# One hybrid encoder layer on eight cores: value, gate and branch products interleaved with the attention heads

## The chip, the cores and the metric

The kernel runs on the 8 cores of one Trainium2 chip, one launch for the whole step. The time is that of the device in microseconds (us), of the slowest core. Most of the work is float32 products made of "r" halves: an operand is split into a high half, rounded to what TensorE multiplies in its fast float32 form (fp32r), and a low half, the rest; hi x hi, hi x lo and lo x hi are added in PSUM.

## What is computed

One layer on 1024 prompt positions (one stream) and 16 new positions for each of 8 running streams: a half-step feed-forward block, a token mixer, a second half-step feed-forward block and a last norm. The change touches the mixer alone. Cut to what matters:

```python
h = modulate(rms_norm(x, p['norm']), mod[:, 3], mod[:, 4])
xr, gr, q, k, v, fl, ga, gb = jnp.split(h @ p['w_in'], IN_SPLITS, axis=-1)
xc, new_buf = causal_conv(xr, conv_buf, p['conv_w'], p['conv_b'])
y_rnn, h_last = rg_lru(xc, h0, p['rg_wa'], p['rg_ba'], p['rg_wx'], p['rg_bx'], p['rg_lam'])
a_out = jax.nn.gelu(gr) * y_rnn
logf = jax.nn.log_sigmoid(fl.astype(jnp.float32) + p['b_fgt'].astype(jnp.float32))
att = attend(q.reshape(heads), k, v, logf).reshape(bsz, t, ATT_W)
z = jax.nn.sigmoid(ga) * (a_out @ p['w_br_rnn']) + jax.nn.sigmoid(gb) * (att @ p['w_br_att'])
x = x + (1 + mod[:, 5][:, None, :]) * (z @ p['w_out'])
```

D_MODEL is 1024, there are 16 heads of 64. `attend` is causal attention with a forget gate for the prompt (16 heads over 1024 keys); for the samples it runs over a cache of 1024 positions and 16 new ones.

## The kernel before

**Who owns what.** Each core computes keys, values and the recurrent branch for all 1040 columns (1024 prompt positions and its 16 sample positions), since they are needed whole, but queries, gates, branches and the output for its own 144 columns (128 prompt rows and 16 sample positions). So a weight block of 1024 rows x 256 columns (1 MB) is used in one of two ways: for values, 9 jobs (`m` = 0 to 8, the last of 16 rows) of 24 products 128x256; in the *own* form (`mm_own`, L376 to L383), two column tiles of 8 steps each, 288 and 144 columns wide, for queries, gates and branches. The halves of the 144 columns lie side by side and are added behind (`own_sum` L386, or `own_tmp` L1021 on ScalarE and a sum at L1148).

**Weights.** `load_w` (L339, SyncE's queue) brings a raw block into one of 2 buffers `w_raw` (6 from the last branch blocks on); ScalarE rounds it into `w_hi` (`split_w_hi`, L353), GpSimd or VectorE subtracts the low half `w_lo` (`split_w_lo`, L362), as the table `LO_ENGINE` says: value blocks 1 to 3 on VectorE, value block 0, all gate blocks and most others on GpSimd. There are 3 buffers for the halves.

**Order.** The stages stand one behind another on every engine, written out by hand:
- the projections, from about 894 us: 16 blocks xr, gr, k, q by four, beside them the recurrence (sigmoids L1090, decay L1098 to L1101 on ScalarE; L1205 to L1223 with the scan L1218 on VectorE), then four times a value block, a ga block and a gb block (ga, gb: the two merging gates). The last recurrence tile falls into the first value block. Values leave through `st` (L1039) and `v_ctx`, a scratch in HBM (L1042, ScalarE's queue); queries are stored once (L1288, SyncE's queue);
- the recurrent branch `brr` (4 own blocks on `aout`, L380), multiplied by its gate at L1517;
- the samples' attention in two groups: scores against the cache (L1319, L1322), exponent (L1420), transposes (L1341), values (L1354), output (L1360); the first heads stand among them;
- 16 heads in pairs: keys come back (L1546, 2 x 256 KB for a head), are rounded (`round_key`, L1558, ScalarE) and get their rest (`key_rest`, L1563, GpSimd); scores (L1595 to L1597) into two banks, minimum (L1694, VectorE), exponent (L1663, ScalarE), transposes (L1605), `pT_hi` (L1658, ScalarE), `pT_lo` (L1697, VectorE), products with the values (L1621), a transpose for each pair (L1630) and `att` (L1674 high, L1688 low). Values come by pairs as `vf` and are split in the core (L1572 ScalarE, L1577 GpSimd);
- late: the attention branch `bra` (4 own blocks on `att`), gated at L1772 and L1774, `z` (L1743, L1769), the output blocks (on `z`), squares and their sum (L1749, L573); then the second feed-forward block, whose sample half multiplies raw float32 weights with the small `h_s` (L1825).

The lines of weights and products that the prediction speaks of:

```python
    def load_w(eng, b):
        n, use, before = RAW_SLOT[b]
        if before >= 0:
            raw_free(eng, before)
...
        eng.dma_start(w_raw[n][:], a["w_blocks"][b]).then_inc(sem(f"w_loaded{n}"), 16)
```

Of the kernel before, what the change touches and what calls it, by code (L numbers as in the profile page):

```python
# [17 lines left out]
F32 = mybir.dt.float32  # L18
# [41 lines left out]
B_LATE = B_PROJ + len(PROJ_BLOCKS)  # L60
# [3 lines left out]

B_DEEP = B_LATE + 8
RAW_RING, HALF_RING = 2, 3
RAW_DEEP, HALF_DEEP = 6, 4


def ring_slots(ring, deep):  # L70

    last, uses, slots = [-1] * deep, [0] * deep, []
    for b in range(N_BLOCKS):
        n = min(range(ring if b < B_DEEP else deep), key=lambda m: last[m])
        slots.append((n, uses[n], last[n]))
        last[n], uses[n] = b, uses[n] + 1
    return slots


RAW_SLOT, HALF_SLOT = ring_slots(RAW_RING, RAW_DEEP), ring_slots(HALF_RING, HALF_DEEP)  # L80

LO_ENGINE = ["vector" if b >= B_FFN2 or b >= B_DEEP and b % 2 == 0 or b in (B_LATE, B_LATE + 1, B_LATE + 4) or
             B_PROJ <= b < B_LATE and PROJ_BLOCKS[b - B_PROJ] in (("v", 1), ("v", 2), ("v", 3)) else "gpsimd"
             for b in range(N_BLOCKS)]
# [4 lines left out]
for _n, (_kind, _i) in enumerate(PROJ_BLOCKS):  # L89
    if _kind == "v":  # L90
        _jobs = [(m, 0) for m in range(9)]
    elif _kind == "xr" and _i == 0:
# [31 lines left out]
def program(nc, ctx, a, o):  # L124
# [26 lines left out]
    lam_t = [sb(ctx, f"lam_t{n}", [128, KT]) for n in range(3)]  # L151
    pad_mask = sb(ctx, "pad_mask", [H, KT])
    wfl_raw = sb(ctx, "wfl_raw", [128, KT, H])
    wfl_hi = sb(ctx, "wfl_hi", [128, KT, H], F32R)
    wfl_lo = sb(ctx, "wfl_lo", [128, KT, H], F32R)
    conv_out = sb(ctx, "conv_out", [128, KT, 2 * PAD])
    rg_out = sb(ctx, "rg_out", [128, KT, 2])
    aout = sb(ctx, "aout", [128, 2, KT, NO], F32R)
    aout_hi, aout_lo = aout[:, 0], aout[:, 1]

    ffn_frame = ExitStack()
    ADA_RING = 4
    c_rep = sb(ffn_frame, "c_rep", [128, 2, D])
    ada_w = [sb(ffn_frame, f"ada_w{n}", [128, D]) for n in range(ADA_RING)]
    ada_junk = sb(ffn_frame, "ada_junk", [128, D])
    x = sb(ffn_frame, "x", [128, KT, T])
    hf0_frame = ExitStack()
    hf0 = sb(hf0_frame, "hf0", [128, KT, CW])
    hf0_frame.close()
    u_hi = sb(ffn_frame, "u_hi", [128, 2, T], F32R)  # L170
    u_lo = sb(ffn_frame, "u_lo", [128, 2, T], F32R)
    gu = [sb(ffn_frame, f"gu{n}", [128, CW]) for n in range(3)]
    ffn_frame.close()

    x_own = sb(ctx, "x_own", [128, KT, NO])
    hf1_frame = ExitStack()
    hf1 = sb(hf1_frame, "hf1", [128, KT, CW])
    hf1_frame.close()
    q_own = sb(ctx, "q_own", [128, KT, NO])
    k_new = sb(ctx, "k_new", [128, KT, ST])  # L180
    v_new = sb(ctx, "v_new", [ST, D])
    gl = sb(ctx, "gl", [128, KT, NO])
    ga = sb(ctx, "ga", [128, KT, NO])
    gb = sb(ctx, "gb", [128, KT, NO])
# [89 lines left out]
    for n in range(RAW_RING, RAW_DEEP - 2):  # L274
        w_raw.append(sb(deep_frame, f"w_raw{n}", [128, 2048]))
# [57 lines left out]
    def load_w(eng, b):  # L333
# [3 lines left out]
        elif n >= RAW_RING:  # L337
            deep_free(eng)
# [1807 lines left out]
```

## Time and profile before

| | |
|---|---|
| median of 3 runs | 1614.91 us (1612.53 to 1616.66) |
| the profiled execution | 1615.64 us |
| its span on core 1, the slowest | 1613.8 us |
| spans of the eight cores | 1593.4 to 1613.8 us |
| granted TensorE clock of the cores (mean, 1 is full) | 0.956 to 0.966 |
| first projections start / values start | about 894 / 1137.5 us |
| `brr` starts / first sample score / last value product of the heads | 1275.4 / 1283.4 / 1411 us |
| late stage, until the sum of squares is done | 1412.9 to 1461.5 us |

The span is that of the profiled core; all rows are from core 1. A window's row gives for each engine its busy time and how many instructions, and the clock TensorE was granted as a mean. TensorE's matmuls overlap: a listed duration is longer than the distance to the next one, so the cost of a job is read from start to start. A wait is put down to what ended it.

### The profile page before, as it was taken

What the parts mean: (1) busy time and instruction counts of PE and PEld (TensorE: products, weight loads), DVE (VectorE), ACT (ScalarE), POOL (GpSimd) and SP (SyncE); (2) the same over time, 40 slices, a digit from 0 to 9 for tenths busy, and PEclk for the clock granted to TensorE, in tenths of its full rate; (3) what the DMA queues carried; (4) which work ended last, traced back from release to release, by engine and by line L of the source; (5) the groups of instructions that cost most, each with busy time, mean ns of one, the idle gap of its engine ahead of it and who ended that gap; (6) DMA issues with size and microseconds to landing.
All of it is one profiled execution on the core that took longest, in us unless ns stands there. A gap on an engine that the chain in (4) does not pass through costs nothing. (4 is left out here: it accounts for less than half of the span.)

```text
span 1613.8 us, 23705 instructions; the slowest of 8 cores (1593.4 to 1613.8 us)
## 1 busy us (share of the span) xinstructions
PE 1469.8 (91%) x9953; PEld 1385.7 (86%) x9953; DVE 938.5 (58%) x1401; ACT 587.7 (36%) x834; POOL 520.8 (32%) x228
## 2 busy tenths in 40 slices
PE   1396999999999999999998999999999968878997
PEld 0296999999999999999996989999999847776775
DVE  5976475665746666470427747857510346577674
ACT  2451211111111111111124674574533348545554
POOL 3453233232333233232233334334233227540000
PEclk9698999999999999999998999999999979889999
DMA  8714323241322414211100222223335696633872
GB/s 242 232 47 137 105 79 126 73 168 66 118 105 79 146 63 157 105 53 53 53 27 1 65 89 97 97 89 120 97 130 183 197 249 159 234 131 118 275 269 87
DMA packets 59114, 198.49 MB, mean 123 GB/s; under 512 B 5248, under 2 KB 26512, under 8 KB 45312
## 3 DMA queue, kind: packets, MB, share of 16 engines
q1 hardware_dynamic: 51776, 187.27, 35.5%
q10 hardware_dynamic: 7232, 9.71, 1.7%
q8 instruction: 78, 1.28, 0.3%
q14 instruction: 28, 0.23, 0.0%
HBM read 186.11 MB, written 10.86 MB: 122 GB/s over the span
## 5 line engine op out<-in xcount | busy, mean ns | idle before, releaser
L395 PE MATMUL psum<-acts,w_hi 128*128 128x348 f32 (+1 forms) x1440 | 466.8, 324 | 25.1 <-DVE acts L641 23.5
L362 POOL TENSOR_TENSOR w_lo<-w_raw,w_hi 128x2048 fp32r<-128x2048 f32 x65 | 303.0, 4663 | 513.9 <-ACT w_hi L353 513.9
L396 PE MATMUL psum<-acts,w_hi 128*128 128x348 f32 (+1 forms) x1440 | 466.4, 324 | 0.0
L397 PE MATMUL psum<-acts,w_lo 128*128 128x348 f32 (+1 forms) x1440 | 462.9, 321 | 0.0
L353 ACT ACTIVATE w_hi<-w_raw 128x2048 fp32r<-128x2048 f32 x106 | 202.4, 1911 | 305.0 <-PE psum L397 180.8
L395 PEld LDWEIGHTS psum<-acts,w_hi 128*128 128x128 f32 x1440 | 272.5, 189 | 29.8 <-issue 24.8
L511 DVE CUSTOM_DVE_ANT_0 ada_junk<-ada_w,c_rep 128x1024 f32<-128x1024 f32 x168 | 277.0, 1649 | 27.9 <-DMA b_ada<-in_b_ada 12.0
L396 PEld LDWEIGHTS psum<-acts,w_hi 128*128 128x128 f32 x1440 | 272.1, 189 | 1.3 <-issue 0.5
L397 PEld LDWEIGHTS psum<-acts,w_lo 128*128 128x128 f32 x1440 | 272.5, 189 | 0.0
L755 DVE SCALAR_TENSOR_TENSOR x<-psum,mods,x 128x328 f32<-128x328 f32 (+1 forms) x352 | 160.6, 485 | 76.2 <-PE psum L397 76.2
L395 PE MATMUL psum<-u_hi,w_hi 128*128 128x348 f32 (+1 forms) x528 | 173.1, 328 | 16.6 <-POOL u_lo L751 8.6
L740 DVE TENSOR_TENSOR gu<-psum,gu 128x348 f32<-128x348 f32 (+1 forms) x66 | 34.2, 518 | 246.3 <-PE psum L397 162.6
L751 POOL TENSOR_TENSOR u_lo<-gu,u_hi 128x348 fp32r<-128x348 f32 (+1 forms) x66 | 81.6, 1237 | 276.6 <-ACT u_hi L733 276.6
L396 PE MATMUL psum<-u_lo,w_hi 128*128 128x348 f32 (+1 forms) x528 | 170.4, 323 | 0.0
L397 PE MATMUL psum<-u_hi,w_lo 128*128 128x348 f32 (+1 forms) x528 | 170.2, 322 | 0.0
L362 DVE TENSOR_TENSOR w_lo<-w_raw,w_hi 128x2048 fp32r<-128x2048 f32 x41 | 94.0, 2301 | 74.3 <-ACT w_hi L353 74.1
L733 ACT ACTIVATE u_hi<-gu 128x348 fp32r<-128x348 f32 (+1 forms) x66 | 32.6, 495 | 281.8 <-DVE gu L740 281.8
L395 PEld LDWEIGHTS psum<-u_hi,w_hi 128*128 128x128 f32 x528 | 100.3, 190 | 19.1 <-DVE x L755 10.2
L396 PEld LDWEIGHTS psum<-u_lo,w_hi 128*128 128x128 f32 x528 | 100.8, 191 | 0.1
L397 PEld LDWEIGHTS psum<-u_hi,w_lo 128*128 128x128 f32 x528 | 100.2, 190 | 0.0
L395 PE MATMUL psum<-w_hi,acts 128*128 128x256 f32 (+1 forms) x288 | 81.0, 281 | 2.1 <-DVE w_lo L362 2.1
L396 PE MATMUL psum<-w_lo,acts 128*128 128x256 f32 (+1 forms) x288 | 80.6, 280 | 0.0
(285 smaller groups left out, 2221.8 us busy)
## 6 DMA issues: line engine op xcount, KB each, us to landing
w_raw<-in_w_blocks SPq DMA_DIRECT2D x106, 1024.0 KB, 7.2
ada_w<-in_w_ada SPq DMA_DIRECT2D x88, 512.0 KB, 4.3
kf<-k_ctx SPq DMA_DIRECT2D x32, 256.0 KB, 4.5
k_ctx<-st ACTq DMA_DIRECT2D x8, 512.0 KB, 2.7
v_ctx<-st ACTq DMA_DIRECT2D x8, 512.0 KB, 4.4
kc<-in_cache_k SPq DMA_DIRECT2D x4, 1024.0 KB, 11.4
vc<-in_cache_v SPq DMA_DIRECT2D x4, 1024.0 KB, 9.8
vf<-v_ctx SPq DMA_DIRECT2D x8, 512.0 KB, 5.2
```

The costliest lines, as they stand in the source:

```text
L353: eng.activation(w_hi[m][:], w_raw[n][:], ACT.Copy).then_inc(sem("w_hi_done"), 1)
L362: eng.tensor_tensor(w_lo[m][:], w_raw[n][:], w_hi[m][:].bitcast(F32), ALU.subtract).then_inc(sem(f"w_lo_{name}"), 1)
L395: eng.matmul(out, w[0], act[0], start=first, stop=False)
L396: eng.matmul(out, w[0], act[1], start=False, stop=False)
L397: return eng.matmul(out, w[1], act[0], start=False, stop=last)
L511: eng.tensor_tensor_reduce(ada_junk[:], ada_w[n % ADA_RING][:], c_rep[:, s, :], 1.0, 0.0, ALU.mult, ALU.add, mods[:, n // KT, n % KT, s:s ...
L733: eng.activation(ffn_u(t, c)[0], ffn_gu(n, c), ACT.Copy).then_inc(sem("u_hi0"), 1)
L740: eng.tensor_tensor(ffn_gu(n, c), up_bank(n, 1)[:, 0:ffn_width(c)], ffn_gu(n, c), ALU.mult).then_inc(sem("u_done0"), 1)
L751: eng.tensor_tensor(lo, ffn_gu(n, c), hi.bitcast(F32), ALU.subtract).then_inc(sem("u_lo0"), 1)
L755: last = eng.scalar_tensor_tensor(xt[:, d, at], bank[:, local], mods[:, gate, d, s:s + 1], xt[:, d, at], ALU.mult, ALU.add)
```

## The change

The projections keep only xr, gr, k and q. All that follows until the output blocks is one list, `MIX`, that every engine walks through in its own way (`mix_tensor`, `mix_scalar`, `mix_vector`, `mix_gpsimd`, `mix_sync`). An item is a value job `("v", block, m)`, a half block by rows (`ga`, `gb`, `brr`, `bra`), a part of the heads' preparation (`prep`), a head's step (`step`), or a piece of the samples' attention.

- **Steps.** Step h multiplies head h-2 with its values, transposes head h-1 and scores head h. Two value jobs stand between steps 3 to 10; half blocks of gb between steps 11 and 13; nothing between steps 13 and 18.
- **By rows.** Gates, branches and output now take the own rows as the stationary side (128 columns of the activations) and 512 columns of weights as the moving side: a block holds half of the 1024 input rows for 512 output columns, 12 products 128x512 in place of two own column tiles. The samples' 16 columns are multiplied apart, from the raw float32 block (`rows_samples`, 16 products with 128 columns, each of which the trace lists as two), so a raw buffer is free only when that is done (`rows_sampled`). `z` and the output then need transposes back (`z_turn`, `out_turn`).
- **Order.** ga stands first, among value block 0; brr among block 1 and 2; gb behind the values; the samples' attention behind the heads, among the blocks of bra.
- **Low halves.** Value blocks 1 to 3 move to GpSimd (from VectorE), gb 0 to 3 are there; ga 2 and 3, all of brr, bra and out go to VectorE.
- **Values.** They are split as they are produced (ScalarE high, VectorE low), stored with both halves by 32 stores on SyncE's queue (in place of 8 on ScalarE's), and read back by head (16 x 0.5 MB in place of 8 x 0.5 MB by pairs), ready to use: L1572 and L1577 of before are gone.
- **Loads.** `LOAD_AT` and `SPLIT_AT` name the item behind which a block is loaded and split. There are 2 raw buffers until the third bra block.

```diff
-PROJ_BLOCKS = ([(kind, i) for i in range(4) for kind in ("xr", "gr", "k", "q")] +
-               [(kind, i) for i in range(4) for kind in ("v", "ga", "gb")])
-LATE_BLOCKS = [(kind, j) for kind in ("brr", "bra", "out") for j in range(4)]
+P1_BLOCKS = [(kind, i) for i in range(4) for kind in ("xr", "gr", "k", "q")]
+MIX = (
+    [("ga", 0), ("ga", 1)] + v_jobs(0, 0, 3) + [("ga", 2)] + v_jobs(0, 3, 6) + [("ga", 3)] + v_jobs(0, 6, 9) +
...
+    v_jobs(3, 0, 2) + [("step", 7)] + v_jobs(3, 2, 4) + [("step", 8)] + v_jobs(3, 4, 6) + [("step", 9)] +
+    v_jobs(3, 6, 8) + [("step", 10)] + v_jobs(3, 8, 9) +
+    [("gb", 0), ("step", 11), ("gb", 1), ("gb", 2), ("step", 12), ("gb", 3)] + [("step", h) for h in range(13, 17)] +
+    [("step", 17), ("scores", 0), ("step", 18), ("bra", 0), ("turn", 0), ("bra", 1), ("scores", 1), ("values", 0), ("bra", 2),
+     ("out_s", 0), ("turn", 1), ("bra", 3), ("values", 1), ("zturn", 0), ("out_s", 1)])
+LATE_BLOCKS = [(kind, j) for kind in ("bra", "out") for j in range(4)]
...
+P2_GPSIMD = [block_of(*_kind) for _kind in (("v", 1), ("v", 2), ("v", 3), ("gb", 0), ("gb", 1), ("gb", 2), ("gb", 3))]
+LO_ENGINE = ["vector" if b >= B_P2 + 3 and b not in P2_GPSIMD else "gpsimd" for b in range(N_BLOCKS)]
...
-    v_dram = scratch("v_ctx", [128, KT, D])
+    v_dram = scratch("v_ctx", [KT, 128, H, 2 * HD])
...
+    def ring_tensor_wait(eng, item):
+        r = RING_JOBS[item]
+        if r < 2:
+            eng.wait_ge(sem("proj_free"), NJ)
...
+            if pair == 0:
+                eng.wait_ge(sem("proj_free"), NJ)
+                eng.wait_ge(sem("h_s_zero"), 1)
...
+        last.then_inc(sem("rows_sampled"), 1)
...
+        eng.dma_start(v_dram[m][:, 4 * i:4 * i + 4, :], v_st[n][:].bitcast(F32).rearrange("p h l d -> p h (l d)")
+                      ).then_inc(sem(f"v_stored{n}"), 16)
...
+    def step_tensor(eng, h, pairs_before):
+        if 2 <= h < H + 2:
+            head_values(eng, h - 2, pairs_before)
+        if 1 <= h < H + 1:
+            head_turn(eng, h - 1)
+        if h < H:
+            head_scores(eng, h)
+        if h >= 4 and h % 2 == 0:
+            pair_turn(eng, (h - 4) // 2)
```

`NJ` is the number of projection jobs: `proj_free` at `NJ` says that ScalarE and the others have taken over every bank of the projections.

**First place: SyncE's queue where the projections end.** `w_raw<-in_w_blocks` is the load of a block, `own_summed` counts the sums of the own queries on GpSimd, `rows_sampled` the half blocks whose sample products are done. Before:

```order
L923 DMA bd<-in_w_gates 128x256 [waits ri_full] x2
L339 DMA w_raw<-in_w_blocks 128x2048 [waits w_lo_gpsimd] x7
L339 DMA w_raw<-in_w_blocks 128x2048 [waits w_lo_vector]
L339 DMA w_raw<-in_w_blocks 128x2048 [waits w_lo_gpsimd] x2
L339 DMA w_raw<-in_w_blocks 128x2048 [waits w_lo_vector]
```

Changed:

```order
L409 DMA w_raw<-in_w_blocks 128x2048 [waits w_lo_gpsimd] x4
L1843 DMA q_own_prompt<-q_own 128x8x128 [waits own_summed]
L409 DMA w_raw<-in_w_blocks 128x2048 [waits rows_sampled,w_lo_gpsimd] x2
L409 DMA w_raw<-in_w_blocks 128x2048 [waits w_lo_gpsimd]
L1327 DMA v_ctx<-v_st_75 128x512 [waits ring_free]
L1327 DMA v_ctx<-v_st_76 128x512 [waits ring_free]
```

The weights of value block 0 (the first of the two that wait for `rows_sampled`) now stand behind the queries' store and behind the sample products of ga 0; before, they were one in a row of loads that waited for low halves alone. The stores of the values have come onto this queue.

**Second place: ScalarE where the heads end.** `pT_hi` and `pr` are a head's two steps, `att` the high half of a pair's output, `w_hi` a weight block, `sp` the exponent of the samples. Before:

```order
L1663 ACTIVATE pr,stat<-psum,stat 128x1024 [waits pa_t,pa_mn]
L1658 ACTIVATE pT_hi<-psum 128x1024 [waits pa_pv,pa_t]
L1674 ACTIVATE att<-psum 128x128 [waits pa_ot] x2
L580 ACT_TABLE_LOAD
L580 ACTIVATE cols<-cols 128x1 [waits sqrt_table]
L353 ACTIVATE w_hi<-w_raw 128x2048 [waits brr_full,w_loaded1]
```

Changed:

```order
L1669 ACTIVATE pT_hi<-psum 128x1024 [waits pa_pv,pa_t]
L1681 ACTIVATE att<-psum 128x128 [waits ring_full]
L1795 ACTIVATE sp,stat<-psum,stat 128x1040 [waits s_min]
L423 ACTIVATE w_hi_129<-w_raw_126 128x2048 [waits key_rest,pa_pv,w_loaded3]
L1681 ACTIVATE att<-psum 128x128 [waits ring_full]
L423 ACTIVATE w_hi<-w_raw_127 128x2048 [waits rows_full,w_loaded4]
```

The last pair's `att`, which the attention branch needs, now stands behind the first sample exponent and one weight block; before, it followed its heads at once.

## Rows read from the trace of the kernel before

**Rows 1.** Windows: stretch, its us, busy PE, PEld, DVE, ACT, POOL, clock, DMA.

```profile
1275.00:1302.00 27.00, 21.03 (x168) 18.16 (x168) 10.53 (x16) 9.61 (x9) 10.34 (x3) 0.99 0.98 236
1302.00:1324.00 22.00, 17.15 (x182) 10.49 (x182) 12.90 (x16) 10.68 (x14) 4.70 (x2) 0.66 0.83 253
1336.00:1412.00 76.00, 65.79 (x453) 59.92 (x452) 46.63 (x84) 51.12 (x70) 49.16 (x21) 0.90 0.70 208
1412.00:1460.00 48.00, 39.64 (x264) 38.97 (x264) 38.05 (x58) 22.39 (x27) 18.66 (x7) 0.84 0.37 132
```

**Rows 2.** PE's waits, 1137 to 1460 us: total, times, longest.

```profile
PE psum L1595 <- POOL k_rest L1563: 6.9, 6, 3.4
PE psum L1319 <- DMA kc<-in_cache_k: 5.9, 1, 5.9
```

**Rows 3.** PE's timeline, products that set the prices: start, us, line, names.

```profile
1137.53 0.28 PE L395 MATMUL psum<-w_hi,acts 128*128 128x256 f32 x1
...
1140.35 0.28 PE L395 MATMUL psum<-w_hi,acts 128*128 128x256 f32 x1
...
1418.91 0.29 PE L380 MATMUL psum<-att,w_hi 128*128 128x288 f32 x1
...
1420.86 0.29 PE L380 MATMUL psum<-att,w_hi 128*128 128x288 f32 x1
...
1501.00 0.40 PE L395 MATMUL psum<-w_hi,h 128*128 128x512 f32 x1
...
1503.55 0.40 PE L397 MATMUL psum<-w_hi,h 128*128 128x512 f32 x1
...
1507.17 1.95 PE L1825 MATMUL psum<-w_raw,h_s 128*32 128x128 f32 x64
```

**Rows 4.** PE's timeline, one head and the next one's start.

```profile
1363.38 0.44 PE L1595 MATMUL psum<-k_hi,q_both 128*128 128x512 f32 x1
...
1364.42 1.03 PE L1605 MATMUL psum<-ident,pr 128*128 128x128 f32 x8
1365.21 1.09 PE L1621 MATMUL psum<-vs,pT_hi 128*128 128x128 f32 x8
...
1367.04 0.30 PE L1630 MATMUL psum<-ident,o_rows 128*128 128x128 f32 x1
```

**Rows 5.** ACT's timeline where the projections pass into the values.

```profile
1136.34 1.17 ACT L1098 ACTIVATE xpad<-rt,sp 128x1040 f32<-128x1040 f32 x1
...
1142.66 1.91 ACT L353 ACTIVATE w_hi<-w_raw 128x2048 fp32r<-128x2048 f32 x1
```

**Rows 6.** POOL's timeline there.

```profile
1144.65 4.72 POOL L362 TENSOR_TENSOR w_lo<-w_raw,w_hi 128x2048 fp32r<-128x2048 f32 x1 [27.06 <-ACT w_hi L353]
1149.32 1.97 POOL L1148 TENSOR_TENSOR q_own<-own_tmp 128x144 f32<-128x144 f32 x2
```

**Rows 7.** DVE's timeline, one operation in two recurrence tiles.

```profile
1131.88 1.24 DVE L1208 TENSOR_TENSOR it<-it,xpad 128x1040 f32<-128x1040 f32 x1
...
1144.92 5.55 DVE L1208 TENSOR_TENSOR it<-it,xpad 128x1040 f32<-128x1040 f32 x1
```

**Rows 8.** DMA issues, 1100 to 1420 us: KB each, median us to landing.

```profile
w_raw<-in_w_blocks SPq DMA_DIRECT2D x23, 1024.0 KB, 6.9
kf<-k_ctx SPq DMA_DIRECT2D x32, 256.0 KB, 4.5
```

**Rows 9.** DMA issues, 1276 to 1330 us alone, where the caches come in.

```profile
kf<-k_ctx SPq DMA_DIRECT2D x8, 256.0 KB, 11.3
```

**Rows 10.** Groups of all engines by form, 1137 to 1460 us: busy, mean ns, idle before.

```profile
L1697 DVE TENSOR_TENSOR pT_lo<-psum,pT_hi 128x1024 fp32r<-128x1024 f32 x16 | 19.6, 1222 | 15.4 <-ACT pT_hi L1658 15.4
L1694 DVE TENSOR_REDUCE stat<-psum 128x1 f32<-128x1024 f32 x16 | 19.5, 1220 | 4.6 <-PE psum L1597 4.5
L1663 ACT ACTIVATE pr<-psum,stat 128x1024 f32<-128x1024 f32 x16 | 17.8, 1113 | 3.6 <-DVE stat L1694 3.6
L1658 ACT ACTIVATE pT_hi<-psum 128x1024 fp32r<-128x1024 f32 x16 | 16.3, 1020 | 11.5 <-PE psum L1605 11.4
```

More of the change, by code:

```diff
@@ L73, in ring_slots @@
     for b in range(N_BLOCKS):
[L74 removed]
+        size = max(sizes[at] for at in sizes if at <= b) if b >= min(sizes) else 0
+        n = min(range(size), key=lambda m: ends[m])
         slots.append((n, uses[n], last[n]))
[L76 removed]
+        ends[n], last[n], uses[n] = end_of(b), b, uses[n] + 1
     return slots
[L80 removed]
@@ L161, in program @@
[L161 to L172, printed above, removed]
@@ new lines, in program, with put @@
+    o_rows = [sb(ctx, f"o_rows{n}", [128, 128]) for n in range(2)]
+    small_space = sb(ctx, "small_space", [128, 384])
+    arena = sb(ctx, "arena", [128, 38544])
+    ARENA, END = 75168, 75168 + 4 * 38544
+    SMALL = ARENA - 4 * 384
+    ACTS_AT = END - 4 * 2 * KT * T
+    bump = [ARENA]
+    def put(name, shape, dt=F32, at=None):
+        if at is not None:
+            bump[0] = at
+        size = 4
+        for n in shape[1:]:
+            size *= n
+        tile = nc.alloc_sbuf_tensor_at(name, shape, dt, offset=bump[0])
+        bump[0] += (size + 31) // 32 * 32
+        assert bump[0] <= END, name
+        return tile
@@ new lines, in rows_tensor @@
+    def rows_tensor(eng, kind, n):
+        b, half = block_of(kind, n), n % 2
+        wait_w(eng, b)
+        if half == 0:
+            rows_moved_wait(eng, kind, n // 2)
+        if (kind, n) == ("brr", 0):
+            eng.wait_ge(sem("aout_lo"), 1)
+        if (kind, n) == ("bra", 0):
+            eng.wait_ge(sem("ring_free"), len(RING_JOBS))
+        if kind == "out":
+            eng.wait_ge(sem("z_lo"), half + 1)
+        hi, lo, _, at = ROW_ACTS[kind]
+        for kk in range(KT // 2):
+            k = KT // 2 * half + kk
+            last = mm3(eng, rows_bank(kind, n), (hi[:, k, at:at + OWN], lo[:, k, at:at + OWN]), w_cols(b, kk, 0, 512, 512),
+                       k == 0, k == KT - 1)
+        last.then_inc(sem("rows_full"), 1)
@@ new lines, in mix_tensor @@
+    def mix_tensor(eng):
+        values = pairs = 0
+        for item in MIX:
+            kind = item[0]
+            if kind == "v":
+                v_tensor(eng, *item[1:])
+            elif kind in ("ga", "brr", "gb"):
+                rows_tensor(eng, *item)
+                rows_samples(eng, *item, values)
+                pairs += item[1] % 2
+            elif kind == "bra":
+                rows_tensor(eng, *item)
+            elif kind == "step":
+                step_tensor(eng, item[1], pairs)
+                values += 2 <= item[1] < H + 2
+            elif kind == "scores":
+                sample_scores(eng, item[1])
+            elif kind == "turn":
+                sample_turn(eng, item[1])
+            elif kind == "values":
+                sample_values(eng, item[1])
+            elif kind == "out_s":
+                sample_out(eng, item[1])
+            elif kind == "zturn":
+                z_turn(eng, item[1])
@@ new lines, in late_tensor @@
+        eng.wait_ge(sem("mixed"), MIXED["zs"] + 2)
+        for j in range(2):
+            last = eng.transpose(ps[2][:, 128 * j:128 * j + 128], gb_s[:, j, :], ident[:])
+        last.then_inc(sem("late_turned"), 1)
+        rows_tensor(eng, "out", 1)
+        rows_samples(eng, "out", 0, 0)
+        rows_samples(eng, "out", 1, 0)
+        rows_tensor(eng, "out", 2)
+        rows_samples(eng, "out", 2, 0)
+        out_turn(eng, 0)
+        rows_tensor(eng, "out", 3)
+        rows_samples(eng, "out", 3, 0)
```

1367 lines of the change are left out of this document (753 added, 614 removed).

## The prediction

> **What bounds the kernel now.** The time is read from one stretch, from the end of the projections at 1137.5 us to the sum of squares at 1461.5: ahead of it and behind it the instructions stay as they were. I read the windows first, then PE's waits, then PE's, ScalarE's and GpSimd's timelines at the seams.
>
> PE is the bound, but not evenly. The windows show where it is not filled [rows 1]: where the caches arrive (6 us idle of 27, then 4.9 of 22 at a mean granted clock of 0.66), in the heads (10.2 of 76, clock 0.90) and in the late stage (8.4 of 48, clock 0.84). The waits name causes: low halves of keys from GpSimd (6.9 us in 6 pieces) and one wait for the cache (5.9) [rows 2]. After such idle time PE goes on at the lower of its two clocks, 1.2 GHz, so a hole costs more than its length.
>
> How much is there? Full-clock prices, start to start: a value job 2.82 us [rows 3]; an own column tile 1.95, so a block 3.9 [rows 3]; a head 1.04 (scores) + 0.79 (transposes) + 1.83 (values) = 3.66, with its half of a pair transpose about 3.7 [rows 4]. So 36 value jobs 101.5, 20 own blocks 78, 16 heads 59.5, the samples' attention some 15, the sum of squares 2: 256 us of the 324. **68 us are idle or half clock**; the change wants to fill them with value, gate and branch products.
>
> **The change, part by part.**
>
> *Products.* A block by rows is 12 products 128x512; eleven take 2.55 [rows 3], so 2.78. To it come the samples' products: 64 listed ones serve two blocks in 1.95 [rows 3], 0.97 a block. That is 3.75 against 3.9, times 20: -3. The transposes of z and output give back about 2. So the work stays at 255, and all turns on the holes.
>
> *A. Where the projections end.* Before, the first value job follows the last query product at once, at 1137.53 [rows 3], while ScalarE still computes the last decay until 1142.4 and only then rounds the next weights [rows 5]. Now every bank of the projections must be taken over first: ga 0 waits for ScalarE's last copy at 1142.4 to 1142.8, 5.4 us of idle PE. ga 1 needs its low half, which GpSimd ends at 1149.4 [rows 6]; with the clock halved by the hole it ends about 1154. The weights of value block 0 may be loaded only after ga 0's sample products and, in SyncE's order, after the queries' store, which waits for the sums that end at 1151.3 [rows 6]. Load 6.9 [rows 8], rounding 1.9 [rows 5], low half 4.7 [rows 6]: value block 0 starts about 1165.5, after another 11 or 12 idle. Value block 0 and ga then end about 1201 where the same work ended about 1178.5: **+22.5**. Below: if the load lands in 4.8 and the rest overlaps, +18; above +26.
>
> *B. The filled part*, to gb 3. 27 value jobs 76.2, brr and gb 8 x 3.75 = 30, thirteen steps at 3.4 (the first two are partial) 43.7: 150. I add 3 for seams, 2 for preparation, 1.8 for a clock that falls once, and 7.6 for gb 2, whose raw buffer is that of gb 0: it can be loaded only when gb 0's sample products are done, and load, rounding and low half (6.9 + 1.9 + 4.7, behind a key rest) are longer than the step and the block that cover them. End about 1365. The cover of all low halves is two value jobs, 5.6 us, for each step.
>
> *C. Steps 13 to 17, unfilled.* The scores now have one set of banks, since value jobs took the others. The loop from a head's transposes to the next: high half 1.02, low half 1.22, values 1.83, transposes 0.79 is 4.9 [rows 4, 10], with the hand-overs 5.2; on VectorE the minimum (1.22) and on ScalarE the exponent (1.11) stand between the halves [rows 10], and three weight blocks' halves (1.9 on ScalarE; VectorE's no row here shows, bounded by 1.2 from another two-input operation [rows 7] and by GpSimd's 4.7 [rows 6]; I take 2.3) are pushed in between. I take 7.5 a step, 37.5 for five; the bounds are 26 and 42. Before, the whole heads' stage ran at 76 us for some 15 steps, 5.1 each, waits for keys included. So the filling wins back the holes of the first steps and gives some of it away here. Sample scores start about 1402.5.
>
> *D. Samples, attention branch, output.* From here stand 15 + 30 + 2 + 2 us of products, 49 in all, and then holes: the last pair's high half stands on ScalarE behind the sample exponent and one weight block, some 7 us for PE at the first bra block; the second cache groups, a second half of the values, 3; the last raw buffers, which the samples of bra free only late, and the rounding ahead of the squares, 7. The sum of squares is done 66 us on, at **1468.5, against 1461.5: +7**. The cache load that cost 5.9 [rows 2] is gone from the path, as it is issued during the unfilled steps.
>
> *No term:* the splitting of values by pairs leaves ScalarE and GpSimd (1.0 and 2.4 us for each pair beside PE's work) and comes back as small operations beside value jobs; the 32 stores are hidden behind jobs of 2.82 us, if SyncE's queue flows.
>
> The profiled execution is 1615.6, 0.7 above the median of the runs shown; 1615.6 + 7 is 1622.6, against the median **1622**.
>
> **A rule against the change.** Low halves of seven blocks now run on GpSimd beside the heads. In one recurrence tile VectorE's product of two operands took 5.55 us in place of 1.24, in the time in which GpSimd split a block (1144.65 to 1149.4) [rows 6, 7]. By the Trainium skill, "SBUF — State Buffer", section "Who interferes with whom", a VectorE instruction with two SBUF inputs and a GpSimd instruction that reads SBUF exclude each other for their whole length; the trace agrees, 5.55 against 1.24. I count nothing for it in the sum, since a head's own VectorE operations read PSUM (`pT_lo` keeps 1.22 with key rests all around it [rows 10]), and the weight halves on VectorE mostly have slack; it is a rival below.
>
> **Rivals.**
> 1. *Faster (other side).* The unfilled steps run at the loop's 5.2 instead of 7.5: -11.5; and the wait of the last pair is covered by the transposes and sample scores that stand ahead: -5. Then 1605, down to 1598 if gb 2 doesn't wait either. For it: 68 us lie open, and the filled steps have slack for every key. Against: the hole at the start is certain in the order. It decides if PE's wait per unfilled step is below some 2 us.
> 2. *About the same.* Half of that: 1611 to 1619.
> 3. *SyncE's queue.* Stores, keys, values and weights stand in one line, each store with a wait. In the crowded stretch keys landed in 11.3 us in place of 4.5 [rows 8, 9]. If each of twelve filled steps is stretched by 1.2 us: +15, 1637. Against: the DMA engines are much less loaded here than there (0.98). By the Trainium skill, "DMA: Bandwidth & Descriptors", section "Issuing engines are not separate DMA queues", moving stores from ScalarE to SyncE would change only the time of issuing; this speaks against this rival, and no row here tests it.
> 4. *VectorE and GpSimd block one another.* Six weight halves on VectorE (brr, bra) meet key rests or weight halves on GpSimd and hold up a minimum or a `pT_lo` by 2 each, at most by 4.3 (5.55 less 1.24 [rows 7]): +12, 1634.
> 5. *The fill doesn't happen*, PE waiting in the filled steps as before: this is rival 3's size and in its chance.
>
> **The numbers.** Forecast 0.34 (1617 to 1628 alone, a fifth of it within 0.3%); rival 1 0.33; rival 2 0.13; rival 3 0.12; rival 4 0.08. 0.3% is 4.8 us, what a measurement can tell from no change. Faster by more: 0.33; within: 0.13 + 0.07 = 0.20; slower: 0.27 + 0.12 + 0.08 = 0.47. The range leaves out half of the two slow rivals' upper ends and what lies below rival 1's lowest: 1598 to 1640.
>
> **What would show it.** A: PE idle 5 us behind the last query product, then 11 to 12 ahead of the first value product, released by a low half on GpSimd. B: two value jobs between steps and no wait for keys; one wait of 6 to 9 at gb 2. C: steps 13 to 17 7 to 8 us apart. D: a wait of 5 to 9 at the first bra product for `att`. I am wrong if the first value product starts before 1158, if the unfilled steps come every 5 us, or if filled steps (two jobs and a step, 9.3 us) take over 10.5.

## The result, and the profile after

The changed kernel is slower: 1645.41 us as the median of 4 runs against 1613.72 for the kernel before; the ratio is 1.0185, 95% interval 1.0146 to 1.0223. Forecast were 1622 in a range of 1598 to 1640. The sign was right, the size was not: 8 us were forecast, some 30 measured. One of the four runs, in which the cores of one die were granted a lower clock, took 1790.85 us; such runs count in the medians of all runs, but in no ratio here.

The page of the changed kernel, profiled on its slowest core, core 4 (busy time, share, instructions; then the clock granted to TensorE in 40 slices of 41 us, in tenths):

```profile
span 1646.8 us, 24307 instructions; the slowest of 8 cores (1629.5 to 1646.8 us)
PE 1480.2 (90%) x10213; PEld 1380.0 (84%) x10213; DVE 933.5 (57%) x1404; ACT 584.6 (35%) x838; POOL 475.3 (29%) x216
...
PEclk9697999999999999999999999999899997598999
```

PE has hardly more work (it was busy for 1469.8 us before), but there is a slice of clock 0.5 that the kernel before didn't have. Its clock in the same 40 slices was:

```profile
PEclk9698999999999999999998999999999979889999
```

The slowest core is another one before and after, and the cores leave the first feed-forward block up to 13 us apart. So I read every core's trace at marks counted from the start of its last own-form product of the projections (L380 before, L450 after), and took the median of eight. The last column is the rest of the span behind the sum of squares.

```
                      first head's  last head's  first sample  last product of    rest of
                      scores        values       scores        sum of squares     span
before                176.9         268.0        146.4         318.9              151.8
changed                99.0         282.8        283.2         352.4              152.5
```

The whole loss is in the stage the prediction walked through: **+33.5 us**, with nothing behind it (+0.7). (Ahead of the first mark the median core is 2 us later, far less than the 13 by which the cores differ there.) Note that the profiled core of before had 324.2 in this stage, 5 above the median core.

PE's waits in the changed kernel, 1130 to 1530 us (total, times, longest), the answer to [rows 2]:

```profile
PE psum L457 <- POOL w_lo L432: 18.5, 3, 11.5
PE psum L1636 <- issue: 9.8, 1, 9.8
PE psum L1636 <- DVE pT_lo L1709: 9.5, 3, 4.9
PE psum L457 <- DVE att L1714: 6.6, 1, 6.6
PE psum L457 <- DVE w_lo L432: 5.5, 3, 2.1
PE psum L457 <- ACT own_tmp L1072: 5.2, 1, 5.2
PE psum L457 <- DVE v_st L1315: 4.1, 1, 4.1
PE psum L635 <- ACT sq L2013: 3.7, 1, 3.7
```

The waits for keys and for the first cache group's keys are gone (L1612, the scores, waits 0.2 us in all), and the eight above stand in their place. Shorter ones are left out, the longest of them 3.3 us (for `h`, as before) and 2.8 us (for the samples' cached values). PE's timeline at the end of the projections, the answer to [rows 3]:

```profile
1133.39 0.34 PE L453 MATMUL psum<-acts,w_hi 128*128 128x288 f32 x1
1138.95 0.76 PE L457 MATMUL psum<-w_hi,acts 128*128 128x512 f32 x1 [5.22 <-ACT own_tmp L1072]
...
1148.37 1.08 PE L1420 MATMUL psum<-w_raw,h_s 128*32 128x128 f32 x32
1160.97 0.58 PE L457 MATMUL psum<-w_hi,acts 128*128 128x256 f32 x1 [11.52 <-POOL w_lo L432]
```

The two holes of term A, 5.2 and 11.5, are there. PE and the filled steps, from the scores of head 9 to those of head 10, then gb 2:

```profile
1326.08 0.48 PE L1612 MATMUL psum<-k_hi,q_both 128*128 128x512 f32 x1
...
1335.42 0.48 PE L1612 MATMUL psum<-k_hi,q_both 128*128 128x512 f32 x1
...
1357.70 0.80 PE L457 MATMUL psum<-w_hi,acts 128*128 128x512 f32 x1 [6.63 <-POOL w_lo L432]
```

This filled step takes 9.34 us, with no wait in it; from head 3 to head 10 the steps take 9.3 and 9.8 us in turn. gb 2 waits 6.6. Then the unfilled steps:

```profile
1381.12 1.97 PE L1636 MATMUL psum<-vs,pT_hi 128*128 128x128 f32 x8 [4.94 <-DVE pT_lo L1709]
...
1388.13 0.41 PE L1644 MATMUL psum<-ident,o_rows 128*128 128x128 f32 x1
1398.39 1.94 PE L1636 MATMUL psum<-vs,pT_hi 128*128 128x128 f32 x8 [9.85 <-issue]
```

The wait of 9.85 has no releaser by name. It is ahead of products that need `vs`, the values read back; SyncE's queue shows where that load stood:

```profile
1372.90 1.74 SPq L1726 DMA_DIRECT2D kc<-in_cache_k  x2
1374.68 6.54 SPq L1732 DMA_DIRECT2D vc<-in_cache_v  x2
1381.33 21.10 SPq L1585 DMA_DIRECT2D vs<-v_ctx  x3
```

The loads for heads 13 to 15 are issued behind four cache loads of 1 MB. In 1370 to 1400 us two `vs` loads were issued, and they took 13.9 and 17.0 us to land. With 17.0, the one of head 13, issued at 1381.33, lands at 1398.3, where PE goes on. The windows (busy PE, PEld, DVE, ACT, POOL, clock, DMA share, GB/s) give the clock:

```profile
1360.00:1380.00 20.00, 15.32 (x143) 12.72 (x141) 8.93 (x16) 11.35 (x15) 5.24 (x2) 0.93 0.69 198
1380.00:1400.00 20.00, 9.04 (x38) 8.38 (x38) 8.93 (x9) 8.11 (x9) 2.36 (x1) 0.50 0.91 279
1400.00:1420.00 20.00, 15.39 (x66) 14.08 (x65) 6.91 (x13) 4.37 (x6) 0.00 (x0) 0.50 0.53 184
1420.00:1440.00 20.00, 13.38 (x58) 7.36 (x57) 4.02 (x4) 4.91 (x5) 0.00 (x0) 0.57 0.33 106
```

From 1381 to 1437 us, in steps 14 to 17, the first sample scores and the wait behind them, PE runs at 1.2 GHz. The lowest mean in [rows 1] is 0.66, over 22 us.

### The profile page after: what moved, and what is told of

It is laid out like the page before. It is cut to its first block and busy times, and to the rows that moved or that the text cites. A ratio compares the mean times of both kernels' runs of the same rounds, so it can differ in the third digit from the quotient of the medians.

```text
span 1646.8 us, 24307 instructions; the slowest of 8 cores (1629.5 to 1646.8 us)
## 1 busy us (share of the span) xinstructions
PE 1480.2 (90%) x10213; PEld 1380.0 (84%) x10213; DVE 933.5 (57%) x1404; ACT 584.6 (35%) x838; POOL 475.3 (29%) x216
## 5 line engine op out<-in xcount | busy, mean ns | idle before, releaser
L457 PE MATMUL psum<-acts,w_hi 128*128 128x348 f32 (+1 forms) x1440 | 468.1, 325 | 23.9 <-DVE acts L706 22.5
L432 POOL TENSOR_TENSOR w_lo<-w_raw,w_hi 128x2048 fp32r<-128x2048 f32 x59 | 275.2, 4665 | 428.4 <-ACT w_hi L423 428.1
L432 DVE TENSOR_TENSOR w_lo<-w_raw,w_hi 128x2048 fp32r<-128x2048 f32 x47 | 107.2, 2289 | 74.3 <-ACT w_hi L423 74.3
L457 PE MATMUL psum<-w_hi,acts 128*128 128x256 f32 (+2 forms) x320 | 99.5, 311 | 29.8 <-POOL w_lo L432 18.5
L458 PE MATMUL psum<-w_lo,acts 128*128 128x256 f32 (+2 forms) x320 | 96.6, 302 | 0.0
```

Source lines behind the costliest of these rows:

```text
L432: eng.tensor_tensor(w_lo[m][:], w_raw[n][:], w_hi[m][:].bitcast(F32), ALU.subtract).then_inc(sem(f"w_lo_{name}"), 1)
L457: eng.matmul(out, w[0], act[0], start=first, stop=False)
L458: eng.matmul(out, w[0], act[1], start=False, stop=False)
```

## The experiments

Each is read by its ratio to the kernel before, run beside it on the same chip, and by the stage (last query product to sum of squares, median of eight cores; 318.9 before, 352.4 changed). The medians of the stage rest on one profiled execution each; between the cores of an execution it varies by 5 to 14 us. So a difference of medians of 2 or 3 us can't be told from none, and one of 4 or 5 is shown only together with the wait that is gone.

```
kernel                 ratio to before (95%)        first     last     stage
                                                    scores    values
changed                1.0185 (1.0146 to 1.0223)    99.0      282.8    352.4
v0_first               1634 and 1636 us, no interval 89.6     273.6    344.3
v0_own_banks           1.0122 (1.0080 to 1.0165)    88.8      273.4    343.5
caches_behind_values   1.0130 (1.0088 to 1.0171)    99.6      276.9    347.4
att_first              1.0150 (1.0108 to 1.0191)    99.0      283.8    347.9
gb_spread              1.0125 (1.0076 to 1.0174)    99.5      276.9    346.9
lows_on_vector         1.0173 (1.0121 to 1.0226)    99.8      284.3    355.5
warm_steps             1.0149 (1.0085 to 1.0212)    99.4      282.0    349.7
four_together          1.0009 (0.9985 to 1.0033)    90.6      262.0    326.0
bra_lows_gpsimd        0.9990 (0.9973 to 1.0007)    89.6      256.0    322.1
ga_later               1.0039 (1.0019 to 1.0058)    93.4      264.5    328.4
seven_together         1.0027 (1.0015 to 1.0038)    94.1      261.3    324.5
seven_warm             0.9990 (0.9974 to 1.0006)    95.1      257.5    319.6
six_warm               0.9953 (0.9935 to 0.9971)    89.8      251.8    316.8
six_warm_squares       0.9959 (0.9946 to 0.9972)    88.9      251.9    314.2
```

### The start: v0_first, v0_own_banks

```diff
-    [("ga", 0), ("ga", 1)] + v_jobs(0, 0, 3) + [("ga", 2)] + v_jobs(0, 3, 6) + [("ga", 3)] + v_jobs(0, 6, 9) +
+    v_jobs(0, 0, 2) + [("ga", 0)] + v_jobs(0, 2, 4) + [("ga", 1)] + v_jobs(0, 4, 6) + [("ga", 2)] + v_jobs(0, 6, 8) +
+    [("ga", 3)] + v_jobs(0, 8, 9) +
```

> Value block 0 stands ahead of ga 0 in the list, with its four ga blocks among its jobs, so its weights are loaded during the projections. Theory 'start' (the hole behind the projections is worth about 20 us): the 11.5 us wait ahead of the first value product is gone, the 5.2 us one for the last copy stays, the time falls by 12 to 17 us against the changed kernel, to about 1630. Rival 'the hole is filled back later' (another wait, for gb 2 or for values, ends last anyway): less than 5 us.

The stage falls by 8.1 us, between what the theory (12 to 17) and the rival (below 5) expected. The 11.5 us wait is gone, but ga 1 and a later block now wait for low halves, 5.4 us the longest at the start. v0_own_banks adds exact waits for the ring's two banks:

```diff
-            eng.wait_ge(sem("proj_free"), NJ)
+            eng.wait_ge(sem("proj_free"), NJ - 2 + r)
```

> As v0_first, and the first two value jobs wait only for the projection jobs that last used their own two banks, in place of all of them. Theory 'start': the 5.2 us wait goes as well and the clock does not fall at the seam; first head's scores some 6 to 8 us earlier after the last query product than in v0_first (82 to 84 us, 89.6 there, 99.0 in the changed kernel), the stage 6 to 8 us shorter than its 344. Rival: ga 0, which still needs all banks and its low half, takes over the wait; below 3 us.

The stage is 0.8 us shorter: the rival's case. The wait of 5.2 for ScalarE is gone, and ga 0 waits 6.0 us for its low half on GpSimd in its place, then ga 1 another 4.3.

### The queue: caches_behind_values

```diff
             elif item == ("gb", 3):
                 acts_free(eng)
                 eng.dma_start(fs_f, fs_dram).then_inc(sem("fs_loaded"), 16)
-                load_cache_k(eng, 0)
-                load_cache_v(eng, 0)
...
                 step_sync(eng, item[1])
+                if item[1] == 14:
+                    load_cache_k(eng, 0)
+                if item[1] == 15:
+                    load_cache_v(eng, 0)
```

> The cache loads of the samples are issued behind the value loads of heads 14 and 15 in place of ahead of those of heads 13 to 15. Theory 'queue' (head 13's or 14's values stood behind 4 MB of caches, 9.8 us of idle PE, and the half clock that followed): the 9.8 us wait is gone, 8 to 15 us gained, less what the sample scores then wait for their keys (0 to 8). Rival 'half clock alone' (steps 13 to 17 are slow because of the clock, whatever the load does): below 3 us.

The 9.8 us wait is gone from the list, and the last value product comes 5.9 us earlier, the sum of squares 5.0. That is less than the 8 us expected at the least. The waits for `pT_lo` are four (13.4 us) in place of three (9.5): where the step waited for its values it now waits 3.9 us for `pT_lo`. What a step without filler takes by itself is shown under six_warm. On SyncE's queue the values are now issued from 1370.7 us on in place of 1381.3 (core 4 in both); whether they were late by that or by sharing the DMA engines with the caches (busy 0.91 of the time from 1380 to 1400 us in the changed kernel) this run doesn't tell apart.

### The end of the heads: att_first, gb_spread

```diff
-    [("step", 17), ("scores", 0), ("step", 18), ("bra", 0),
+    [("step", 17), ("step", 18), ("scores", 0), ("bra", 0),
```

> The changed kernel with step 18 (the last pair's transpose and its copy) ahead of the first sample scores. Theory: the 6.6 us wait of the first attention branch product (for att, behind the sample exponent and one weight block) goes, PE waits about 1 us ahead of the transpose instead; the stage from the last query product to the sum of squares falls by 5 to 8 us from 352.4. Rival: the branch then waits for its weights' low half instead, below 2 us.

The stage is 4.5 us shorter, just below the 5 to 8 expected. The wait for `att` (6.6 us) is gone from the list; the waits for VectorE's low halves grew from 5.5 to 8.3 us in this kernel's profile, so a part went to the rival.

```diff
-    v_jobs(3, 0, 2) + [("step", 7)] + v_jobs(3, 2, 4) + [("step", 8)] + v_jobs(3, 4, 6) + [("step", 9)] +
-    v_jobs(3, 6, 8) + [("step", 10)] + v_jobs(3, 8, 9) +
-    [("gb", 0), ("step", 11), ("gb", 1), ("gb", 2), ("step", 12), ("gb", 3)] +
+    v_jobs(3, 0, 2) + [("step", 7)] + v_jobs(3, 2, 3) + [("gb", 0), ("step", 8)] + v_jobs(3, 3, 5) + [("step", 9)] +
+    v_jobs(3, 5, 6) + [("gb", 1), ("step", 10)] + v_jobs(3, 6, 8) + [("step", 11)] + v_jobs(3, 8, 9) +
+    [("gb", 2), ("step", 12), ("gb", 3)] +
```

> The changed kernel with gb 0, 1, 2 among the value jobs of steps 7 to 11 and gb 3 behind step 12; the same instructions. Theory: the wait of gb 2 for its low half (6.6 us and 2 of half clock) is covered by two steps and value jobs: 6 to 9 us less. Rival: the steps that get one value job fewer fill less, and what is won at gb 2 comes back as waits for keys or pT_lo: below 3 us.

The stage is 5.5 us shorter, just below the 6 to 9 expected. Three waits for GpSimd's low halves (18.5 us) became two (11.7), the long one at the start among them.

### The engine of the low halves: lows_on_vector, bra_lows_gpsimd

```diff
-P2_GPSIMD = [block_of(*_kind) for _kind in (("v", 1), ("v", 2), ("v", 3), ("gb", 0), ("gb", 1), ("gb", 2), ("gb", 3))]
+P2_GPSIMD = []
```

> All low halves from value block 1 on are VectorE's, so the part of the change that gave them to GpSimd is undone. Theory (GpSimd's low halves cost only where a block is waited for, at gb 2): the waits for GpSimd's low half in the middle fall from 18.5 to about 14 us, 2 to 4 us faster. Rival 'exclusion' (GpSimd's work blocks VectorE's two-operand work beside the heads): 8 to 12 us faster. Rival 'VectorE too full': filled steps longer than 9.4 us, slower.

There is no gain: 355.5 for the stage, 3 us more, and a ratio that can't be told from the changed kernel's. So neither of the first two theories holds: giving these seven blocks to GpSimd is not what made the kernel slower. PE's waits for GpSimd's low halves fall from 18.5 to 11.8 us, and those for VectorE's rise from 5.5 to 10.4. The filled steps still take 9.3 and 9.8 us, so they are not longer, as the third theory had it. As the edit also gives VectorE more two-operand work, it is no clean test of the exclusion; the changed kernel's own trace is one. There VectorE's low halves of weight blocks last 2.28 to 2.29 us each and `pT_lo` 1.21 to 1.23 (core 4): none was held up. The opposite move was made on four_together (below):

```diff
-P2_GPSIMD = [block_of(*_kind) for _kind in (("v", 1), ("v", 2), ("v", 3), ("gb", 0), ("gb", 1), ("gb", 2), ("gb", 3))]
+P2_GPSIMD = [block_of(*_kind) for _kind in (("v", 1), ("v", 2), ("v", 3), ("gb", 0), ("gb", 1), ("gb", 2), ("gb", 3),
+                                              ("bra", 0), ("bra", 1), ("bra", 2))]
```

> four_together, and the low halves of the first three bra blocks on GpSimd in place of VectorE. In four_together VectorE's low halves (2.3, then 4.5 us) stand ahead of the minimum and pT_lo of steps 13 and 15, and PE waits 4.9 and 4.1 us there. Theory 'VectorE in the loop': these two waits fall to about 2 (the loop's own), 4 to 6 us less of four_together's 326.0 for the stage. Rival 'ScalarE in the loop' (the table loads and w_hi on ScalarE hold the loop as long): below 2 us. Rival exclusion: GpSimd's split blocks VectorE: slower.

It comes out as its first theory said: the waits of 4.9 and 4.1 for `pT_lo` are at most 2.4 now, the last values come 6.0 us earlier, the stage ends 3.9 earlier. (By the ratios alone the two kernels can't be told apart.) VectorE's timeline in four_together, on core 5, shows the cause. A low half, late because ScalarE first loads a table and makes the high half, stands ahead of the minimum and of `pT_lo`:

```profile
1360.84 2.29 DVE L433 TENSOR_TENSOR w_lo<-w_raw,w_hi 128x2048 fp32r<-128x2048 f32 x1 [3.62 <-ACT w_hi L424]
...
1363.77 1.21 DVE L1707 TENSOR_REDUCE stat<-psum 128x1 f32<-128x1024 f32 x1
1364.90 1.22 DVE L1710 TENSOR_TENSOR pT_lo<-psum,pT_hi 128x1024 fp32r<-128x1024 f32 x1
```

### Together: four_together, ga_later, seven_together

four_together is v0_own_banks, att_first, gb_spread and caches_behind_values in one.

> v0_own_banks, att_first, gb_spread and caches_behind_values in one kernel. If the holes add up: 352.4 less 15 (start), 5 (caches), 6 (att), 7 (gb 2) = about 319 for the stage, the time of the kernel before, 1613. Rival 'low clock': the holes share one stretch of low clock, so their sum is less than the parts; above 1620. Rival other way: with fewer holes the clock stays up in steps 13 to 18, and it is below 1608.

The stage is 326.0: the four parts alone gave 8.9 + 4.5 + 5.5 + 5.0 = 23.9 us, together 26.4. The holes add up, with neither rival's loss nor gain, and the kernel is level with the one before (1.0009, 0.9985 to 1.0033). On top of it ga_later puts five value jobs ahead of ga 0, and the queries' store behind a load (that part of the edit, in `mix_sync`, is left out here):

```diff
-    v_jobs(0, 0, 2) + [("ga", 0)] + v_jobs(0, 2, 4) + [("ga", 1)] + v_jobs(0, 4, 6) + [("ga", 2)] + v_jobs(0, 6, 8) +
-    [("ga", 3)] + v_jobs(0, 8, 9) +
+    v_jobs(0, 0, 5) + [("ga", 0)] + v_jobs(0, 5, 7) + [("ga", 1)] + v_jobs(0, 7, 8) + [("ga", 2)] + v_jobs(0, 8, 9) +
+    [("ga", 3)] +
```

> four_together with five value jobs ahead of ga 0 and the load of ga 1's weights ahead of the queries' store on SyncE's queue. Theory: the waits of ga 0 and ga 1 for their low halves (6.0 and 5.8 us, the latter behind a load that stood behind the store) are covered, first scores 8 to 14 us earlier than 90.6 after the last query product. Rival: the clock and the later ga blocks take part of it over, below 5.

This was a miss: 8 to 14 us earlier were expected for the first scores, and they come 2.8 us later; the stage is 2.4 us longer. PE now waits 11.1 us ahead of the third value job. seven_together, which has this edit and the same wait, shows why. PE's wait, and VectorE and GpSimd ahead of it:

```profile
1150.06 0.58 PE L459 MATMUL psum<-w_hi,acts 128*128 128x256 f32 x1 [11.15 <-DVE v_st L1317]
```

```profile
1140.50 5.42 DVE L1237 TENSOR_TENSOR it<-it,xpad 128x1040 f32<-128x1040 f32 x1
...
1146.89 2.33 DVE L1247 TENSOR_TENSOR_SCAN xc<-rt,it 128x1040 f32<-128x1040 f32 x1
...
1149.59 0.75 DVE L1317 TENSOR_TENSOR v_st<-psum,v_st 128x256 fp32r<-128x256 f32 x2
```

```profile
1140.21 4.61 POOL L434 TENSOR_TENSOR w_lo<-w_raw,w_hi 128x2048 fp32r<-128x2048 f32 x1 [27.07 <-ACT w_hi L425]
```

The value jobs' banks are freed by VectorE, which makes the low half; VectorE is in the last recurrence tile until 1149.6. Its product of two operands there takes 5.42 us in place of 1.24 in the tile before, and ends 1.1 us after GpSimd's split, which runs from 1140.2 to 1144.8. By the Trainium skill, "SBUF — State Buffer", section "Who interferes with whom", a VectorE instruction with two inputs in SBUF and a GpSimd instruction that reads SBUF exclude each other, and one waits for the whole of the other. The trace agrees. An estimate of its price is 5.42 - 1.24 = 4.2 of the 11.15 us.

seven_together is four_together with bra_lows_gpsimd's edit, ga_later's, and this one in `late_scalar`:

```diff
-        split_w_hi(eng, B_FFN2)
+        split_w_hi(eng, B_FFN2 + 2)
         out_scalar(eng, 1)
         sqrt_table(eng, 2)
-        split_w_hi(eng, B_FFN2 + 2)
```

> four_together with both edits above, and the halves of the first three blocks of the second feed-forward block ahead of ScalarE's last output copy (squares waited 3.7 us behind them). If all add up: 326 less 10, 5 and 3 = 308 for the stage, some 11 us below the kernel before: 1603. Rival: savings at the start come back as waits for stores and key loads, as more value jobs stand close together; above 1610.

It stays above 1610 as the rival said, with 324.5 for the stage and a ratio of 1.0027, though not by the rival's stores and keys: the 11.1 us wait is ga_later's. 326.0 + 2.4 - 3.9 leaves nothing for the third edit (the squares wait 1.3 us in place of 3.7, but PE waits 4.2 for the output copy).

### The clock: warm_steps, seven_warm, six_warm, six_warm_squares

```diff
+        if 13 <= h < H + 1:
+            wait_gates(eng, "gb", 1)
+            for _ in range(32):
+                eng.matmul(ps[ROWS_BANK][:, 0:128], ident_r[:], causal_r[:], start=True, stop=True)
```

> Steps 13 to 16 each get 32 more small products (128 columns, of constants, into a bank that nobody reads) behind the scores, where PE otherwise waits; no result depends on them. Theory 'clock' (half clock in steps 13 to 18 and the sample scores costs more than the waits themselves): the granted clock between 1380 and 1420 rises well above 0.50 and the time falls by 8 to 15 us. Rival 'the wait is the cost': the clock may rise, but the steps end when values arrive, within 3 us of the changed kernel.

On the changed kernel the stage is 2.7 us shorter, the rival's case for the time, while the clock does rise. The same core as in the result, core 4, in warm_steps:

```profile
1380.00:1400.00 20.00, 14.92 (x99) 14.42 (x98) 9.58 (x12) 6.99 (x7) 0.00 (x0) 0.74 0.66 206
1400.00:1420.00 20.00, 13.23 (x86) 9.68 (x86) 5.89 (x8) 3.88 (x6) 0.00 (x0) 0.76 0.46 159
```

The clock is 0.74 and 0.76 in place of 0.50, but on this core PE still waits 5.1 us ahead of products that need `vs`: the values stand behind the caches at whatever clock. Where that hole is closed, the clock is worth more:

> seven_together with 32 small products of constants more in each of steps 13 to 16, which no result depends on. The values no longer stand behind the caches here. Theory 'clock': the clock between the steps stays near 1.00 and the stage is 3 to 6 us shorter than in seven_together. Rival: the loop is bound by ScalarE's and VectorE's chain, the same within 2 us.

The stage is 4.9 us shorter than in seven_together, in the range of the theory, and the ratio falls from 1.0027 to 0.9990, its interval clear of the other's.

> bra_lows_gpsimd (start as in v0_own_banks, caches behind the values, att first, gb spread, bra's low halves on GpSimd) and 32 small products of constants more in each of steps 13 to 16. Theory 'clock': as in seven_warm against seven_together, 4 to 5 us less for the stage than bra_lows_gpsimd's 322.1, so 317 to 318, at or below the 318.9 of the kernel before, and a time of 1605 to 1609. Rival (the gain of seven_warm came from the other edits' layout): within 2 us of 322.

six_warm is bra_lows_gpsimd with the warm steps, and leaves ga_later's edit out: the stage falls by 5.3 us to 316.8, the ratio to the kernel before is **0.9953 (0.9935 to 0.9971)**: half a per cent faster than the kernel before, and faster than bra_lows_gpsimd (0.9973 at the least). Its clock, and that of bra_lows_gpsimd, in the same stretches (six_warm on core 2, then bra_lows_gpsimd on core 7; both leave the projections at 1131 us):

```profile
1360.00:1380.00 20.00, 20.00 (x175) 19.64 (x174) 11.36 (x16) 11.33 (x14) 12.79 (x4) 1.00 0.92 264
1380.00:1400.00 20.00, 18.93 (x104) 12.34 (x103) 9.20 (x11) 7.89 (x8) 0.00 (x0) 0.83 0.86 300
```

```profile
1360.00:1380.00 20.00, 14.69 (x64) 13.12 (x62) 6.96 (x12) 11.78 (x13) 11.84 (x4) 0.67 0.86 255
1380.00:1400.00 20.00, 14.94 (x62) 10.29 (x62) 7.31 (x12) 3.63 (x6) 4.14 (x1) 0.50 0.70 272
```

The clock is 1.00 and 0.83 in place of 0.67 and 0.50: filling the holes with work that nobody needs pays.

These two traces also show what a step without filler is made of. In bra_lows_gpsimd, steps 13 to 15 and what stands between two of them:

```profile
1356.99 1.08 PE L1638 MATMUL psum<-vs,pT_hi 128*128 128x128 f32 x8 [0.78 <-DVE s_sum L1435]
...
1363.30 1.97 PE L1638 MATMUL psum<-vs,pT_hi 128*128 128x128 f32 x8 [2.45 <-DVE pT_lo L1711]
...
1366.78 1.93 PE L1624 MATMUL psum<-ident,pr 128*128 128x128 f32 x8
1368.36 0.78 PE L1614 MATMUL psum<-k_hi,q_both 128*128 128x512 f32 x1
...
1372.81 1.42 PE L1638 MATMUL psum<-vs,pT_hi 128*128 128x128 f32 x8 [2.33 <-DVE pT_lo L1711]
```

```profile
1370.40 1.23 DVE L1708 TENSOR_REDUCE stat<-psum 128x1 f32<-128x1024 f32 x1 [2.58 <-PE psum L1616]
1371.54 1.22 DVE L1711 TENSOR_TENSOR pT_lo<-psum,pT_hi 128x1024 fp32r<-128x1024 f32 x1
```

VectorE takes the minimum of the scores ahead of `pT_lo`, so the loop runs through the scores: values 3.48, transposes 1.58, scores 2.04, minimum 1.14, `pT_lo` 1.27, together 9.51 us at the lower clock. The step before, with its products at the full clock, took 6.31. In six_warm the same step, dummy products and all, takes 7.32:

```profile
1360.40 1.05 PE L1638 MATMUL psum<-vs,pT_hi 128*128 128x128 f32 x8
...
1367.72 1.05 PE L1638 MATMUL psum<-vs,pT_hi 128*128 128x128 f32 x8
```

> six_warm with the halves of the next feed-forward blocks ahead of ScalarE's last output copy. Theory: of the 3.7 us wait for the squares 1 to 2 us are won. Rival: the output copy then waits for them (4.2 us in seven_together), no gain or a loss of 1 us.

The stage is 314.2, 2.6 us less, but the ratio is 0.9959 (0.9946 to 0.9972), the same as six_warm's within the interval. The wait for the squares falls from 3.7 to 1.4 us and the output copy is waited for 4.2, as the rival had it. Whether the edit is worth 1 or 2 us can't be told here.

## Why the prediction was right in sign and wrong in size

The sum stood at +7 for the stage, where +33.5 came out. Counted from the last query product, on core 4 where no other is named:

- **A, the end of the projections: the holes as forecast, the end 2.5 us late.** Holes of 5.4 and 11 to 12 were forecast, 5.22 and 11.52 came; value block 0 started 27.6 us behind the last query product (28 forecast) and ended with its ga blocks at 66.0 (63.5 forecast). A wait of ga 2 for its low half, 1.75 us with the lower clock behind it, was not in the forecast. That the holes cost time in the end is shown by v0_own_banks, 8.9 us shorter than the changed kernel; it gives back no more, as PE then waits 6.0 and 4.3 us for the low halves of ga 0 and ga 1.
- **B, the filled part: right in kind, 8 us short.** Steps of 9.3 to 9.8 (9.3 forecast) and gb 2 at 6.6 (7.6) stood nearly as forecast. Missing were 4.1 us for `v_st`, VectorE's low half of a value job behind a weight block's low half, 2.1 for a low half ahead of brr 3, with the lower clock behind each, and some 1.5 for the filled steps of 9.8. With A's 2.5, gb 3 ended 10.5 us later than forecast (238.0 against 227.5, core 4).
- **C, steps 13 to 17: the step that failed.** I took 37.5 us, it was 48.0 on core 4. The prediction said of the cache load that it "is gone from the path, as it is issued during the unfilled steps". It was gone from the path of the sample scores, and put onto that of the heads' values: the order of SyncE's queue showed four cache loads ahead of the values of heads 13 to 15, and I counted it as a gain alone. Set against bra_lows_gpsimd, which has neither hole (step 13 until the last values 37.2 us there), step 14 took 17.3 us in place of 9.5, and step 13, where VectorE's low half stood ahead of `pT_lo`, 8.8 in place of 6.3: 10.3 of the 10.8 us between the two. caches_behind_values gives 5.0 us back and bra_lows_gpsimd another 3.9. That 37.5 is so near to 37.2 is luck: I had a loop of 5.2, without the scores and the minimum and with PE at the full clock, and 2.3 for weight blocks; what came is a loop of 6.3 at the full clock and 9.5 at the lower one. Steps 13 to 17, forecast 7 to 8 us apart, stood 8.8, 17.3, 9.6 and 7.8 apart, and none of the three signs of being wrong that I had named looks for that.
- **D, the tail: 3 us short.** 66 us were forecast, 69.2 measured on the median core from the first sample scores on; the wait of 7 for `att` came as 6.6. att_first gives back 4.5.
- **The reference.** I set my walk against the profiled core's 324; the median core of before did the stage in 318.9. That is 5 of the 26.5 us by which the sum fell short, and no mechanism at all. The rest, 21.4, is A to D: on the median core the first sample scores came 18.2 us later than forecast (283.2 against 265), and the tail took 3.2 more.

**The rivals.** Of the first (faster, 0.33) both conditions failed: PE waited more than 2 us in the unfilled steps, and nothing covered the last pair's wait. The third (SyncE's queue stretches the filled steps) named the right queue and the wrong place: the filled steps took at most 9.8 us, not the 10.5 that it needs, and keys landed in 5.1 us. By the Trainium skill, "DMA: Bandwidth & Descriptors", section "Issuing engines are not separate DMA queues", issuing from several engines saves only the time of issuing. The trace agrees as far as it goes: no wait in the filled steps comes from the 32 stores that moved to SyncE. What cost was the order within that queue. The fourth (VectorE and GpSimd exclude each other) did not happen beside the heads of the changed kernel, where no low half and no `pT_lo` was held up. It shows in the recurrence, before and after, and once beside the heads of six_warm: `fs_lo` (both inputs in SBUF) takes 4.12 us beside GpSimd's low halves of bra, 1.23 in the changed kernel, with no wait of PE for it. The range ended at 1640, as the upper bound of C was 42 and no rival had a load that stands in another's way.

**What stays open.** four_together (26.4), bra_lows_gpsimd (3.9) and six_warm (5.3) take together 35.6 us off the stage, more than the 33.5 lost. The last undoes nothing of the change: it removes half-clock time that a loop without filler has, and how much of it the heads of the kernel before had was not tested. The shares of C rest on one profiled execution of each kernel and on different cores. warm_steps on the changed kernel itself gave 2.7 us, which can't be told from none. The new form by rows, which the change brings as well, was not tested by itself.

## What to carry to other kernels

When a table moves a load earlier on a queue, ask who stands behind it there, not only who waits for it: the cache loads left one path and entered another. Where filler is missing at a loop's end, that end runs at the loop's own latency, here at the lower clock; add up every link of that loop, at both clocks. Spread the filler, keep other work (weight halves) off the engines in the loop, and if there is nothing to fill with, try dummy products. And set a forecast against the median core's stage, not against the slowest core's.

## What the runs showed of the hardware

- In the changed kernel PE's products ran at 1.2 GHz from 1381 to 1437 us, with waits of 9.8, 2.4, 2.2 and 6.6 us among them, and came back to the full clock among the first products of the attention branch. In bra_lows_gpsimd, with waits of 2.2 to 2.4 us ahead of each of four steps, the mean clock was 0.67, then 0.50.
- 128 small products more, in four steps, went with a granted clock of 1.00 in place of 0.67 in the same stretch, and with a stage 5.3 us shorter: here a product that nobody reads was cheaper than none.
- A two-operand product of VectorE took 5.42 us beside a GpSimd split of 4.61, and 1.24 alone. `pT_lo`, with one operand in PSUM, kept 1.21 to 1.23 beside GpSimd's work.
- With four cache loads of 1 MB ahead of 0.5 MB loads on the same queue, the two such loads behind them landed in 13.9 and 17.0 us, against 6.7 as the kernel's median.
